# Layer 0 of a two-layer decoder trunk: other accumulator banks for memory and pooling products, weight splits and reciprocals in other places of their queues, column sums between matmuls

## The chip, the cores and the metric

One Trainium2 chip, eight cores. Every core runs the same program on its own slice of tokens, with no exchange between cores. The metric is the device time in microseconds of the slowest core.

## The reference, cut to what matters

The model has 1024 tokens of width 1024 and two layers. Layer 0 is:

```
h = rms_norm(x, g0);  z = h @ w_in            # 768 main columns, 256 memory columns
y_main = pool(z_main)                         # causal means over 2, 4, 8, 16 tokens, minus z, then @ w_pool
kv = rms_norm(mem, gm) @ w_mem_kv             # 256 memory rows: keys and values for 4 heads
y_mem = softmax(q k^T / 8) v                  # q = z_mem
y = concat(y_main, y_mem) @ w_out;  x = x + rms_norm(y, g1)
h = rms_norm(x, g2);  y = (silu(h @ w_gate) * (h @ w_up)) @ w_down;  x = x + rms_norm(y, g3)
```

Layer 1 has the same frame with dilated attention in place of the pooling. The change touches layer 0 only, up to the start of its feed-forward block.

## The kernel before, in words

Each core computes 592 token columns (1024 for the input projection), features on the 128 partitions. To keep fp32 accuracy, each operand is split into a high part (XH, HH, WH) and a low part (XL, HL, WL), and each product is three matmuls: high by high, high by low, low by high (`step`, lines 519 to 527). A weight of 128 x 1024 comes by DMA into one of six ring slots (WR), ScalarE (ACT) copies it into WH, and VectorE (DVE) subtracts to get WL: two instructions a weight, called a split below.

The work is a list of jobs (`plan_jobs`, lines 93 to 168), one weight tile each, in the order in which TensorE (PE) runs them: two memory queries (`in` 6 and 7), the first pooled tile (`in` 3), two memory keys (`memk`), two halves of the memory values (`memv`), five more pooled tiles, six pooling products (`pool`), eight output products (`out`), two memory keys for layer 1, then `gate` and `up` tiles. A job names the PSUM banks that it accumulates in, and the engine that reads them ("a" ACT, "d" DVE). `pair(n)` and `single(n)` deal the banks out in turn. Before its first matmul a job waits in `begin` (line 508) for its low weight and for the last reader of its banks (BANK_FREE).

Each engine walks the same list in order, with its own queue of instructions, and nothing overtakes. ACT and DVE put the split of job j + LOOK (LOOK is 4) at the head of their part of job j, by `weights_hi` and `weights_lo`:

```
weights_lo(j + (LOOK + 1 if j in LAST else LOOK))     # DVE, line 1571
weights_hi(j + (LOOK + 1 if j in LAST else LOOK))     # ACT, line 1142
```

The first round (lines 1573 to 1599 on DVE): for each `in` job DVE moves the product out of its banks into ZB (line 1579). Behind `in` 7 it makes the reciprocals RCM and RC of the memory rows' norms (1584, 1585), which PE turns into rows (`norm_rows`, 607), and it selects the core's query columns QM. Then come the first key products KM (line 1335), and for each pooled tile the sums TS over windows (1371), the pooled tile (1381), its selection (1355), and between them the softmax of the memory attention: the maximum (1459), the reciprocal MST of the sums (`mem_inverse`, 1469). ACT does the exponentials (1068) and scales the probabilities; PE does scores (644), transposes (661) and values (672) in slots behind the `in` jobs.

The last pooling products are n = 0 to 5 in banks (0,1), (2,3), (4,5), (0,1), (2,3), (4,5). DVE reads each into HL (1308), and the first output product takes these tiles in the order 3, 4, 5, 2, 0, 1, 6, 7.

At the entry of the feed-forward block PE runs four jobs (gate 0, up 0, gate 1, up 1) together, one tile of 128 features at a time (lines 794 to 815). Ahead of the last tile stand ten matmuls with a right side of one column (`norm_cols_of`, 593 to 602), which sum the squares over the features. ACT takes the roots, DVE the reciprocals, PE turns them into rows, ACT copies these to RSTD, and DVE scales the first gate product into GT (1623), which frees the banks for gate 2.

Of the kernel before, what the change touches and what calls it, by code (L numbers as in the profile page):

```python
# [56 lines left out]
MEM_AFTER = 1  # L57
MIX_K = ((0, 1), (0, 1, 2), (1, 2))
# [34 lines left out]
def plan_jobs():  # L93
# [16 lines left out]
    for m in (6, 7) + POOL_IN:  # L110
        if m == POOL_IN[0]:

            add("in", 0, m, KT, (4, 5), "d")
            for m in range(2):
                add("memk", 0, m, KT, pair(2), "d")
            b = pair(2)
            for c in range(2):
                add("memv", 0, c, 4, b, "a" if c else None)
        else:
            add("in", 0, m, KT, pair(2), "d")  # L120
    turn[0] = 0
    for m in POOL_OUT:
        add("pool", 0, m, 3, pair(3), "d")
    turn[0] = 0
    for m in range(KT):
        add("out", 0, m, KT, pair(3), "a")
# [86 lines left out]
NADD = KT - 2  # L213

# [5 lines left out]
def build(nc, w_all, x_src, x_tok, x_slots, mem_t, mem_tok, pos, gains, consts, masks, out_t):  # L220
    with ExitStack() as ctx:
# [283 lines left out]
        def _(pe):  # L505
# [13 lines left out]
            def step(outs, wh, wl, rh, rl, first, last):  # L519

                for o, r in zip(outs, rh):
                    MM(o, wh, r, start=first, stop=False)  # L522
                for o, r in zip(outs, rl):
                    MM(o, wh, r, start=False, stop=False)  # L524
                for o, r in zip(outs, rh):
                    ins = MM(o, wl, r, start=False, stop=last)  # L526
# [65 lines left out]

            def norm_cols_of(norm, chunks, sums, last, added, adds, squared, squares):
# [35 lines left out]
            def mem_score(l, u):  # L629
                n, a, w = mem_units(l)[u]  # L630
                q = QM0 if l == 0 else QM1
                if u == 0:
# [6 lines left out]
                    pe.wait_ge(read_by["a"], READ[J["memv", l, 1]][1])  # L639
# [25 lines left out]
            def mem_pv(l, u):  # L665
                n, a, w = mem_units(l)[u]
                pt = PTM0 if l == 0 else PTM1
                pe.wait_ge(m_copied, n + 1)
# [73 lines left out]
            for n, m in enumerate((6, 7) + POOL_IN):  # L742
# [3 lines left out]
                if n == 2:  # L746
                    memory_keys(0, 0)

                    pe.wait_ge(rows_copied, 1)
# [7 lines left out]
            for n, m in enumerate(POOL_OUT):  # L757
# [4 lines left out]
                if n in (0, 3, 4):  # L762
                    pe.wait_ge(mix_lo, (3, 5, 6)[(0, 3, 4).index(n)])
                ks = MIX_K[m % 3]
# [30 lines left out]
            for i in range(KT):  # L795
                pe.wait_ge(h_lo, i + 1)
                if i == KT - 1:
                    norm_cols_of(N_X0, slots, SS, SQ[1], ss2, NADD, sq2, KT)
                rh, rl = hcut(i)
                for n, j in enumerate(js):  # L800
# [12 lines left out]
                    ins = step(out0(j), wh[:, i, :], wl[:, i, :], rh, rl, i == 0, i == KT - 1)  # L813
# [152 lines left out]
        def _(act):  # L966
# [173 lines left out]
            for j, o in enumerate(JOBS):  # L1140
                if (o.kind, o.l) != ("up", 1):
                    weights_hi(j + (LOOK + 1 if j in LAST else LOOK))
# [19 lines left out]
                if (o.kind, o.l) == ("out", 0):  # L1162
# [12 lines left out]
                    if o.i == KT - 1:  # L1175
# [5 lines left out]
                        stream(0, slice(0, NS), 8 * 2, lambda k: HH[:, k, :], sq0, ss0)  # L1181
                        root(N_X0, (0, 5))
# [777 lines left out]
```

## Time and profile before

| | us |
|---|---|
| median of 3 runs | 1011.08 (1008.0 to 1024.39) |
| the profiled execution | 1009.76 |
| its span on the slowest core, core 2 | 1008.0 |
| spans of the eight cores | 1002.6 to 1008.0 |

The span runs from the first to the last instruction of a core; the 1.76 us between it and the time of the execution lie around it. Times in rows count from the start of the span. A row of a timeline has the start, the duration, the engine, the line, the operation with output and inputs, and in brackets the idle time before it and what ended that. PEld is the load of the stationary operand, which overlaps the matmul before. The granted clock is 1.00 at 2.4 GHz.

### The profile page before, as it was taken

To read this page: it belongs to the slowest core of one execution; us is meant where nothing else is said; L and a number is where in the kernel's file an instruction comes from. 1 tells how busy PE (TensorE), PEld (TensorE's weight loads), DVE (VectorE), ACT (ScalarE), POOL (GpSimd) and SP (SyncE) were. 2 spreads that over 40 slices of the span, in tenths; PEclk is the share of its full clock that TensorE was granted. 3 is DMA by queue.
4 is the path that set the end of the run, shared out by engine and by line. 5 is a ranking of instruction groups with operands and counts; after the bars stand their busy time and mean duration, and the time that the engine had idled before them with its cause. 6 is when DMAs were issued, how large, how long until landed. Compare 5 with 4: busy or idle time off the path is not lost.

```text
span 1008.0 us, 15504 instructions; the slowest of 8 cores (1002.6 to 1008.0 us)
## 1 busy us (share of the span) xinstructions
PE 953.5 (95%) x6594; PEld 908.1 (90%) x6594; DVE 508.9 (50%) x795; ACT 416.6 (41%) x738; POOL 60.4 (6%) x77
## 2 busy tenths in 40 slices
PE   5969999999999999999999999999989998899996
PEld 4767778999899999999999999999767898899996
DVE  5386875438553321233333332539653306688865
ACT  5754454533432222222221122327245544667662
POOL 0000000210000000000000000110223213000001
PEclk9989999999999999999999999999899997899999
DMA  9931004420422222222222221245111222778773
GB/s 272 324 101 41 16 18 164 162 84 22 137 71 78 84 85 84 85 76 73 82 84 85 84 74 53 100 142 167 63 64 53 73 87 82 230 237 244 235 237 100
DMA packets 33575, 114.77 MB, mean 114 GB/s; under 512 B 3851, under 2 KB 5771, under 8 KB 33035
## 3 DMA queue, kind: packets, MB, share of 16 engines
q1 hardware_dynamic: 32211, 111.32, 34.5%
q10 hardware_dynamic: 1296, 2.47, 0.7%
q8 instruction: 52, 0.85, 0.3%
q14 instruction: 16, 0.13, 0.0%
HBM read 113.05 MB, written 0.72 MB: 113 GB/s over the span
## 4 chain that ended last, share of the span: by engine, by line
PE 83%; DVE 6%; ACT 4%; DMA 3%; SPq 2%; issue 1%; POOL 1%; POOLq 0%; DVEq 0%; ACTq 0%
PE PP L522 19%; PE PP L526 19%; PE PP L524 18%; PE PP L576 10%; PE PP L577 4%; PE PP L561 3%; DMA MT<-in_mem_tok 2%; PE PP L690 1%; SPq L1799 1%; PE PP L919 1%; PE PP L920 1%; PE PP L921 1%; PE PP L719 1%; DVE WL L1320 1%; PE PP L600 1%
## 5 line engine op out<-in xcount | busy, mean ns | idle before, releaser
L1320 DVE TENSOR_TENSOR WL<-WR,WH 128x1024 fp32r<-128x1024 f32 (+2 forms) x178 | 212.9, 1201 | 183.6 <-ACT WH L972 183.1
L972 ACT ACTIVATE WH<-WR 128x1024 fp32r<-128x1024 f32 (+2 forms) x178 | 179.5, 1014 | 67.6 <-DMA WR<-in_w 67.5
L522 PE MATMUL PP<-HH,WH 128*128 128x296 f32 (+1 forms) x880 | 200.8, 305 | 3.1 <-DVE GT L1623 2.4
L526 PE MATMUL PP<-HH,WL 128*128 128x296 f32 (+1 forms) x880 | 198.9, 303 | 0.0
L524 PE MATMUL PP<-HL,WH 128*128 128x296 f32 (+1 forms) x880 | 198.7, 303 | 0.0
L522 PEld LDWEIGHTS PP<-HH,WH 128*128 128x128 f32 x880 | 145.4, 190 | 5.5 <-DVE WL L1320 2.7
L524 PEld LDWEIGHTS PP<-HL,WH 128*128 128x128 f32 x880 | 145.8, 190 | 0.6
L526 PEld LDWEIGHTS PP<-HH,WL 128*128 128x128 f32 x880 | 145.1, 190 | 0.6
L576 PE MATMUL PP<-H,WH 128*128 128x352 f32 x352 | 102.5, 370 | 6.1 <-DVE WL L1320 3.5
L577 PE MATMUL PP<-H,WL 128*128 128x176 f32 x352 | 88.7, 252 | 0.0
L524 PE MATMUL PP<-IL,WH 128*128 128x296 f32 x352 | 76.7, 299 | 0.0
L522 PE MATMUL PP<-IH,WH 128*128 128x296 f32 x352 | 76.5, 299 | 0.0
L526 PE MATMUL PP<-IH,WL 128*128 128x296 f32 x352 | 76.4, 298 | 0.0
L576 PEld LDWEIGHTS PP<-H,WH 128*128 128x128 f32 x352 | 69.8, 198 | 6.6 <-DVE WL L1320 3.7
L577 PEld LDWEIGHTS PP<-H,WL 128*128 128x128 f32 x352 | 70.9, 202 | 0.0
L1719 POOL TENSOR_TENSOR SS<-SS,SQ 128x176 f32<-128x176 f32 (+1 forms) x30 | 30.8, 1028 | 649.2 <-ACT SQ L1012 648.7
L526 PEld LDWEIGHTS PP<-IH,WL 128*128 128x128 f32 x352 | 57.3, 188 | 0.0
L522 PEld LDWEIGHTS PP<-IH,WH 128*128 128x128 f32 x352 | 57.2, 188 | 0.0
L1192 ACT ACTIVATE GT<-GT 128x592 f32<-128x592 f32 x22 | 15.4, 698 | 101.0 <-DVE GT L1623 101.0
L524 PEld LDWEIGHTS PP<-IL,WH 128*128 128x128 f32 x352 | 57.1, 188 | 0.0
L972 ACT ACTIVATE IH<-PRD 128x592 fp32r<-128x592 f32 x22 | 15.4, 699 | 99.8 <-DVE PRD L1626 99.8
L522 PE MATMUL PP<-XH,WH 128*128 128x512 f32 x128 | 42.2, 411 | 12.3 <-DVE XL L1308 12.3
(194 smaller groups left out, 1391.7 us busy)
## 6 DMA issues: line engine op xcount, KB each, us to landing
WR<-in_w SPq DMA_DIRECT2D x172, 512.0 KB, 4.1
WR<-in_w SPq DMA_DIRECT2D x16, 384.0 KB, 3.5
XS<-in_x SPq DMA_DIRECT2D x8, 512.0 KB, 11.5
XT<-in_x_tok SPq DMA_DIRECT2D x8, 512.0 KB, 19.3
X<-in_slots ACTq DMA_DIRECT2D x8, 296.0 KB, 7.5
MR<-in_mem SPq DMA_DIRECT2D x2, 1024.0 KB, 13.7
WR<-in_w SPq DMA_DIRECT2D x6, 192.0 KB, 2.3
MT<-in_mem_tok SPq DMA_DIRECT2D x1, 1024.0 KB, 23.4
```

Of the source, the lines that this page charges most:

```text
L522: MM(o, wh, r, start=first, stop=False)
L524: MM(o, wh, r, start=False, stop=False)
L526: ins = MM(o, wl, r, start=False, stop=last)
L561: ins = MM(o, w, right[:, k, :], start=first and i == 0, stop=final and i == len(order) - 1)
L576: MM(o, wh[:, i, :], both, start=first and i == 0, stop=False)
L577: ins = MM(o[:, 0:NQ], wl[:, i, :], right[:, k, 0, :], start=False, stop=end)
L600: ins = MM(cols[:, c:c + 1], last[:, a:a + P], ONE, start=False, stop=fresh and i == len(chunks) - 1)
L690: ins = MM(bank(4 + g)[0:QT, 0:w], QF[r, m, QT * t:QT * (t + 1)], KF[m][r, :], start=True, stop=True)
L972: return A(dst, src, ACT.Copy, scale=scale)
L1192: A(g, g, ACT.Silu).then_inc(silued, 1)
L1320: V.tensor_tensor(lo[:, 0:w], raw[:, 0:w], as_f32(hi[:, 0:w]), ALU.subtract).then_inc(w_lo_dve, 1)
L1719: G.tensor_tensor(ss, ss, sq[k % 2], ALU.add).then_inc(added, 1)
```

## The change

Banks: the memory keys take bank 7 and bank 0, the values bank 1, the last pooling product banks (6,7), and the output products begin with (4,5). Queues: `look` gives three more jobs a look-ahead of five; the reciprocals of the memory norms stand ahead of the evacuation of `in` 7, and `mem_inverse(0)` ahead of that of the second pooled tile; the splits of gate 2 and up 2 stand behind the loop that makes the normed tiles. PE: the ten one-column matmuls stand one by one between the matmuls of gate 0 of the last two tiles. Waits move with them: the wait for the copied source rows stands ahead of the first key job, that for the values ahead of the first values product, and the last pooling product waits for the last memory output.

```diff
+POOL_PAIR = (0, 1, 2, 0, 1, 3)
+OUT_PAIR = (2, 0, 1, 2, 0, 1, 0, 1)
...
             for m in range(2):
-                add("memk", 0, m, KT, pair(2), "d")
-            b = pair(2)
+                add("memk", 0, m, KT, ((7,), (0,))[m], "d")
             for c in range(2):
-                add("memv", 0, c, 4, b, "a" if c else None)
+                add("memv", 0, c, 4, (1,), "a" if c else None)
+            turn[0] = 1
...
+def look(j):
+
+    if j in LAST or 0 < j <= J["memk", 0, 0]:
+        return LOOK + 1
+    return LOOK
...
-            def step(outs, wh, wl, rh, rl, first, last):
-
-                for o, r in zip(outs, rh):
-                    MM(o, wh, r, start=first, stop=False)
-                for o, r in zip(outs, rl):
-                    MM(o, wh, r, start=False, stop=False)
-                for o, r in zip(outs, rh):
-                    ins = MM(o, wl, r, start=False, stop=last)
+            def step(outs, wh, wl, rh, rl, first, last, between=None):
+
+                n = 0
+                for w, right in ((wh, rh), (wh, rl), (wl, rh)):
+                    for o, r in zip(outs, right):
+                        ins = MM(o, w, r, start=first and n < len(outs), stop=last and n >= 2 * len(outs))
+                        if between and n < 5:
+                            between(n)
+                        n += 1
                 return ins
...
+            def source_cols(part, i):
+
+                a = P * i
+                if part == 0 and i == 0:
+                    pe.wait_ge(ss2, NADD)
+                if part == 1 and i == 0:
+                    pe.wait_ge(sq2, KT)
+                MM(cols_of(N_X0)[:, i:i + 1], (SS, SQ[1])[part][:, a:a + P], ONE, start=False, stop=False)
...
                 if n == 2:
+                    pe.wait_ge(rows_copied, 1)
                     memory_keys(0, 0)
-
-                    pe.wait_ge(rows_copied, 1)
...
+                if POOL_PAIR[n] == 3:
+                    pe.wait_ge(m_out, len(MEM_Q[0]))
...
-                if i == KT - 1:
-                    norm_cols_of(N_X0, slots, SS, SQ[1], ss2, NADD, sq2, KT)
...
+                    part = {(KT - 2, 0): 0, (KT - 1, 0): 1}.get((i, n))
+                    ins = step(out0(j), wh[:, i, :], wl[:, i, :], rh, rl, i == 0, i == KT - 1,
+                               None if part is None else lambda c: source_cols(part, c))
...
                         stream(0, slice(0, NS), 8 * 2, lambda k: HH[:, k, :], sq0, ss0)
+                        weights_hi(J["up", 0, 2])
...
-                    weights_lo(j + (LOOK + 1 if j in LAST else LOOK))
+                    weights_lo(j + look(j))
...
+                    if o.i == 7:
+                        dve.wait_ge(root_done, N_MEM + 1)
+                        V.reciprocal(RCM[:, :], RC[:, 8:10])
+                        V.reciprocal(RC[:, 8:10], RC[:, 8:10]).then_inc(inv_done, 1)
+                    if j == POOL_ROUND[1]:
+                        mem_inverse(0)
...
                     stream(0, N_Y0, Y, slice(0, NS), 8 * 1, 8 * 2)
+                    weights_lo(J["up", 0, 2])
```

Below, WR_64 to WR_69, WL_70 to WL_75 and WH_76 to WH_81 are the six ring slots, so WL_70 here is the low weight of the second values job; ZB_82 and ZB_83 are the two evacuation buffers. DVE's queue at `in` 7, the second memory query, before the change:

```order
L1579 TENSOR_TENSOR ZB_82<-PP,RS 128x1024 [waits mm_done,rows_copied]
L1320 TENSOR_TENSOR WL_75<-WR_69,WH_81 128x1024 [waits w_hi,read_dve]
L1579 TENSOR_TENSOR ZB_83<-PP,RS 128x1024 [waits mm_done]
L1584 RECIPROCAL RCM<-RC 128x2 [waits root_done,read_dve]
L1585 RECIPROCAL RC<-RC 128x2
L1355 SCALAR_TENSOR_TENSOR QM_86<-ZB_82,CN,QM_86 128x352 [waits late_part]
```

and with it:

```order
L1609 TENSOR_TENSOR ZB_82<-PP,RS 128x1024 [waits mm_done,rows_copied]
L1344 TENSOR_TENSOR WL_75<-WR_69,WH_81 128x1024 [waits w_hi,read_dve]
L1344 TENSOR_TENSOR WL_70<-WR_64,WH_76 128x1024 [waits w_hi]
L1602 RECIPROCAL RCM<-RC 128x2 [waits root_done]
L1603 RECIPROCAL RC<-RC 128x2
L1609 TENSOR_TENSOR ZB_83<-PP,RS 128x1024 [waits mm_done]
L1379 SCALAR_TENSOR_TENSOR QM_86<-ZB_82,CN,QM_86 128x352 [waits late_part,read_dve]
```

The two reciprocals have moved ahead of the evacuation into ZB_83, and the split of the second values job has moved ahead of them.

ACT's queue at the entry of the feed-forward block, from the last square of the normed tiles on (WH_78 and WH_79 are those of gate 2 and up 2, GT_98 is gate 0), before:

```order
L1012 ACTIVATE SQ_106<-X 128x592 [waits ss2]
L1001 ACTIVATE RC<-PP,CN 128x5 [waits mm_done]
L1183 ACT_TABLE_LOAD
L972 ACTIVATE RSTD<-PP 128x256 [waits rows_done]
L972 ACTIVATE RSTD<-PP 128x256
L972 ACTIVATE RSTD<-PP 128x80
L972 ACTIVATE WH_78<-WR_66 128x1024 [waits w_in2]
L1192 ACTIVATE GT_98<-GT_98 128x592 [waits read_dve]
```

and with it:

```order
L1035 ACTIVATE SQ_106<-X 128x592 [waits ss2]
L995 ACTIVATE WH_78<-WR_66 128x1024 [waits w_in2]
L995 ACTIVATE WH_79<-WR_67 128x1024 [waits w_in3]
L1024 ACTIVATE RC<-PP,CN 128x5 [waits mm_done]
L1207 ACT_TABLE_LOAD
L995 ACTIVATE RSTD<-PP 128x256 [waits rows_done]
L995 ACTIVATE RSTD<-PP 128x256
L995 ACTIVATE RSTD<-PP 128x80
L1216 ACTIVATE GT_98<-GT_98 128x592 [waits read_dve]
L995 ACTIVATE IH<-PRD_100 128x592 [waits read_dve]
```

Both copies of weights have moved from behind the copies of RSTD to a place ahead of the root.

PE's queue around the last tile of gate 0 (WH_80, WL_74), where SS and SQ_106 are the squares to be summed, before:

```order
L526 MATMUL PP<-HH,WL_71 128x296 x2
L597 MATMUL PP<-CN,SS 128x1 [waits ss2,h_lo]
L597 MATMUL PP<-CN,SS 128x1 x4
L600 MATMUL PP<-CN,SQ_106 128x1 [waits sq2]
L600 MATMUL PP<-CN,SQ_106 128x1 x4
L522 MATMUL PP<-HH,WH_80 128x296 x2
L524 MATMUL PP<-HL,WH_80 128x296 x2
```

and with it, the first of the rows that go on in the same pattern:

```order
L533 MATMUL PP<-HH,WH_80 128x296 [waits h_lo]
L610 MATMUL PP<-CN,SQ_106 128x1 [waits sq2]
L533 MATMUL PP<-HH,WH_80 128x296
L610 MATMUL PP<-CN,SQ_106 128x1
L533 MATMUL PP<-HL,WH_80 128x296
L610 MATMUL PP<-CN,SQ_106 128x1
L533 MATMUL PP<-HL,WH_80 128x296
L610 MATMUL PP<-CN,SQ_106 128x1
```

The five products from SQ_106 now stand one by one behind matmuls of gate 0; those from SS stand likewise in the tile before.

## Rows read from the trace of the kernel before

**Rows 1.** The page: busy us (share of the span) and instructions of each engine

```profile
PE 953.5 (95%) x6594; PEld 908.1 (90%) x6594; DVE 508.9 (50%) x795; ACT 416.6 (41%) x738; POOL 60.4 (6%) x77
```

**Rows 2.** Waits, 0 to 270 us: engine, line, waited for, us, times, longest

```profile
PE PP L607 <- DVE RC L1585: 2.6, 1, 2.6
...
PE PP L522 <- issue: 1.3, 1, 1.3
```

**Rows 3.** Timeline of PE, 48 to 90 us: start, us, engine, line, operation, idle before

```profile
63.50 0.55 PE L624 MATMUL PP<-WH,MH 128*128 128x256 f32 x1 [4.36 <-DVE KM L1335]
...
72.54 1.13 PE L644 MATMUL PP<-KM,QM 64*128 64x256 f32 x8 [1.02 <-ACT VM L972]
...
88.35 1.77 PE L661 MATMUL PP<-CN,PM 128*128 128x128 f32 x8 [2.27 <-ACT PM L972]
```

**Rows 4.** Timeline of DVE, 48 to 103 us

```profile
48.92 1.22 DVE L1579 TENSOR_TENSOR ZB<-PP,RS 128x1024 f32<-128x1024 f32 x1
53.13 1.23 DVE L1320 TENSOR_TENSOR WL<-WR,WH 128x1024 fp32r<-128x1024 f32 x1 [3.00 <-ACT WH L972]
...
67.01 1.22 DVE L1371 TENSOR_TENSOR TS<-ZB 128x1024 f32<-128x1024 f32 x1
...
80.22 1.23 DVE L1320 TENSOR_TENSOR WL<-WR,WH 128x1024 fp32r<-128x1024 f32 x1 [2.94 <-ACT WH L972]
85.12 1.22 DVE L1579 TENSOR_TENSOR ZB<-PP,RS 128x1024 f32<-128x1024 f32 x1 [3.68 <-PE PP L526]
86.38 0.18 DVE L1469 RECIPROCAL MST<-MST 128x4 f32<-128x4 f32 x1
...
102.34 1.22 DVE L1579 TENSOR_TENSOR ZB<-PP,RS 128x1024 f32<-128x1024 f32 x1 [2.19 <-PE PP L526]
```

**Rows 5.** Windows, PE: us, busy (instructions), granted clock, DMA share, GB/s

```profile
56.00:59.00 3.00, 3.00 (x26) 1.00 0.12 48
...
63.50:66.00 2.50, 2.50 (x12) 0.50 0.03 7
...
90.00:92.00 2.00, 2.00 (x6) 0.50 0.04 8
```

**Rows 6.** Timeline of PE, then of DVE, 159 to 166 us

```profile
159.78 0.51 PE L522 MATMUL PP<-PH,WH 128*128 128x296 f32 x2 [1.97 <-DVE HL L1308]
...
163.83 0.43 PE L522 MATMUL PP<-HH,WH 128*128 128x296 f32 x2
164.10 0.43 PE L524 MATMUL PP<-HL,WH 128*128 128x296 f32 x2
...
163.29 1.22 DVE L1320 TENSOR_TENSOR WL<-WR,WH 128x1024 fp32r<-128x1024 f32 x1
164.82 0.83 DVE L1308 SCALAR_TENSOR_TENSOR HL<-PP,GN,HH 128x592 fp32r<-128x592 f32 x1 [0.31 <-ACT HH L972]
```

**Rows 7.** Timeline of PE, then of ACT and of DVE, 251 to 263 us

```profile
251.02 1.17 PE L597 MATMUL PP<-CN,SS 128*128 128x1 f32 x10
252.05 1.25 PE L600 MATMUL PP<-CN,SQ 128*128 128x1 f32 x10
253.16 0.52 PE L522 MATMUL PP<-HH,WH 128*128 128x296 f32 x2
...
259.66 0.83 PE L522 MATMUL PP<-HH,WH 128*128 128x296 f32 x2 [2.43 <-DVE GT L1623]
...
262.73 0.43 PE L522 MATMUL PP<-HH,WH 128*128 128x296 f32 x2
...
255.84 0.79 ACT L972 ACTIVATE RSTD<-PP 128x256 f32<-128x256 f32 x3
...
257.60 1.22 DVE L1320 TENSOR_TENSOR WL<-WR,WH 128x1024 fp32r<-128x1024 f32 x1 [2.85 <-ACT WH L972]
258.75 0.77 DVE L1623 TENSOR_TENSOR GT<-PP,RSTD 128x592 f32<-128x592 f32 x1
```

**Rows 8.** Windows around the transfers: us, granted clock, DMA share, GB/s

```profile
52.00:53.00 1.00, 1.00 0.13 53
```

More of the change, by code:

```diff
@@ L114, in plan_jobs @@
             for m in range(2):
-                add("memk", 0, m, KT, pair(2), "d")
-            b = pair(2)
+                add("memk", 0, m, KT, ((7,), (0,))[m], "d")
             for c in range(2):
-                add("memv", 0, c, 4, b, "a" if c else None)
+                add("memv", 0, c, 4, (1,), "a" if c else None)
+            turn[0] = 1
         else:
             add("in", 0, m, KT, pair(2), "d")
[L121 to L124, printed above, removed]
+    for n, m in enumerate(POOL_OUT):
+        b = 2 * POOL_PAIR[n]
+        add("pool", 0, m, 3, (b, b + 1), "d")
     for m in range(KT):
-        add("out", 0, m, KT, pair(3), "a")
+        b = 2 * OUT_PAIR[m]
+        add("out", 0, m, KT, (b, b + 1), "a")
     for m in range(2):
@@ L638, in mem_score @@
                     pe.wait_ge(read_by["d"], READ[J["memk", l, 1]][1])
-                    pe.wait_ge(read_by["a"], READ[J["memv", l, 1]][1])
+                    if l:
+                        pe.wait_ge(read_by["a"], READ[J["memv", l, 1]][1])
                 else:
@@ L667, in mem_pv @@
                 pt = PTM0 if l == 0 else PTM1
+                if (l, u) == (0, 0):
+                    pe.wait_ge(read_by["a"], READ[J["memv", 0, 1]][1])
                 pe.wait_ge(m_copied, n + 1)
@@ L812, in _ @@
                     wh, wl = weights(j)
-                    ins = step(out0(j), wh[:, i, :], wl[:, i, :], rh, rl, i == 0, i == KT - 1)
+                    part = {(KT - 2, 0): 0, (KT - 1, 0): 1}.get((i, n))
+                    ins = step(out0(j), wh[:, i, :], wl[:, i, :], rh, rl, i == 0, i == KT - 1,
+                               None if part is None else lambda c: source_cols(part, c))
                     if i == KT - 1:
@@ L1141, in _ @@
                 if (o.kind, o.l) != ("up", 1):
-                    weights_hi(j + (LOOK + 1 if j in LAST else LOOK))
+                    weights_hi(j + look(j))
                 if (o.kind, o.l, o.i) == ("in", 0, 6):
@@ L1582, in _ @@
                     if o.i == 7:
-                        dve.wait_ge(root_done, N_MEM + 1)
-                        V.reciprocal(RCM[:, :], RC[:, 8:10])
-                        V.reciprocal(RC[:, 8:10], RC[:, 8:10]).then_inc(inv_done, 1)
                         for n in range(2):
@@ L1589, in _ @@
                     n = POOL_ROUND.index(j)
-                    if n == 1:
-                        mem_inverse(0)
                     if 0 < n < len(MEM_Q[0]):
```

## The prediction

> **What bounds the kernel now.** I read the page first: the tensor engine PE is busy for 95% of the span [rows 1], so the only time to be had is PE's idle time and the time that it runs at the lower of its two clock levels (2.4 GHz is a granted clock of 1.00, 1.2 GHz is 0.50). Next comes the list of waits, cut to the first 270 us, which holds all that the change touches: PE waits 2.6 us for RC and 1.3 us put down to issue [rows 2]. The timeline of PE has the start of the value job behind 4.36 us of waiting for KM [rows 3], and that of VectorE (DVE) says when each of these waits ends and what stands behind it: the 1.3 us end with its first ZB, at 48.92 + 1.22 us [rows 4], which empties the bank that the first memory job wants. The reader should see three places: the memory projections (49 to 90 us), the last pooling product (158 to 165 us) and the entry into the feed-forward block (251 to 263 us).
>
> **Place 1, memory projections and first round.** Two waits lose their cause. The first memory-key job starts in bank 7, not in the bank of the first input product, so the 1.3 us go. The value job has bank 1 for itself, and no longer waits until DVE has read the first key product (the 4.36 us). The 2.6 us for RC stay: the reciprocals now stand ahead of an evacuation of 1.22 us [rows 4], but a weight split as long, WL_70, now stands ahead of them too, and the queue enters this stretch at 53.13 us as before, behind ACT's WH [rows 4]. Two splits from there end near 55.4 us, so the reciprocals end near 55.6 us, the same as now. PE's two idle stretches of 1.3 and 2.6 us become one of 3.9 us.
> PE then runs keys and values without a stop. The value job starts at 63.50 - 4.36 = 59.1 us, and the half clock that followed its wait can go too: 12 matmuls took 2.50 us at 0.50, where 26 took 3.00 us at 1.00 [rows 5], that is 0.21 against 0.12 us. Its 48 matmuls at 0.12 us end at 64.9 us. DVE has both KM done two splits (1.14 us each, its pace back to back) ahead of the window sum at 67.01 us [rows 4], at 64.7 us. So the first scores, now at 72.54 us [rows 3], could start near 65.1 us: PE's lead is 7.4 us.
> It doesn't keep all of that. Up to the first window sum DVE holds the same instructions in another order, back to back from 53.13 us, so this sum stays at 67.0 us, and behind it the maximum, ACT's exponentials and the split at 80.22 us [rows 4]. Here the change acts: the reciprocal of the sums stood behind the evacuation ZB, which waited for PE until 85.12 us, and started at 86.38 us; now it follows the split directly, at 80.22 + 1.14 + 0.14 = 81.5 us. From the reciprocal to PE's transposes, through ACT's scaling, it was 88.35 - 86.38 = 1.97 us [rows 3, 4]. So they start at 83.5 us: **4.9 us** earlier. PE's next round moves by that much. DVE's second round starts only 3.4 us earlier (85.12 to 81.7), but at the end of this round DVE waited 2.19 us for PE [rows 4], more than the missing 1.5, so the 4.9 us stay through the rounds.
> The clock: PE will idle about 1.8 us before the second scores and 3 us behind them. It was at 0.50 at 90 to 92 us after 2.27 us of idle [rows 3, 5], and I take the same loss again. Bounds: 2.5 us (one more stretch at half clock like it, and the queue a little late) to 7.4 us (the whole lead). I take 4.9, worked out row by row.
>
> **Place 2, pooling products.** The last of six products waited 1.97 us for the banks that the third one used, and then ran 18 matmuls in 163.83 - 159.78 = 4.05 us [rows 6]. At full clock two matmuls take 0.27 us (163.83 to 164.10), 18 take 2.46, so the fall cost 1.59 us. In banks 6 and 7 it starts at once; its new wait, for the last memory output, is over, as ACT has copied that before the product before it ends. What is late next is DVE: the first output product needs the low part HL of the last pooling product at its sixth tile. PE would be there at 163.83 + 5 x 0.82 - 3.56 = 164.4 us. HL follows the split at 163.29 us: 163.29 + 1.14 + 0.83 = 165.2 us [rows 6]. That gives back 0.9 us. Sum: 1.97 + 1.59 - 0.9 = **2.7 us**. Bounds: 1.0 (the new wait makes the clock fall again) to 3.6. The other order of banks in the output products meets readers that are done long before: nothing.
>
> **Place 3, entry into the feed-forward block.** PE waited 2.43 us for GT, and then ran at half pace from 259.66 to 262.73 us: 12 matmuls in 3.07 us instead of 6 x 0.27 = 1.64, a loss of 1.43 us [rows 7]. GT stood behind a weight split that waited 2.85 us for its WH, which ACT made only behind the copies of RSTD. Now both splits are made in the time in which ACT and DVE wait for the column sums (some 7 us each). GT then follows the copies, 255.84 + 0.79 us, at about 256.7 instead of 258.75 us: 2.06 us. An idle of about 0.4 us should let the clock stay up: **3.5 us**. Bounds: 2.0 (the clock falls all the same) to 3.9.
>
> **Column sums.** The ten products with a one-column right side, two passes each, took 1.03 + 1.11 = 2.14 us [rows 7], 0.10 us a pass, and the second group shows 0.08 us for the return to other products. Put between matmuls, one of the two passes of each can load its weights under the matmul before it, and the next matmul's own load then shows instead. I count **0 us**, nearest to the 0.10 us a pass; bounds -0.8 (ten returns at 0.08 us with nothing hidden) to +2.1 (all hidden).
> The Trainium skill, TensorE: Matmul & The Clock Gate, LDWEIGHTS (loading the stationary operand), gives a load of 128 columns 107 ns, and its step-by-step part has the engine take a load into a background buffer while a matmul runs. By the first the trace agrees (0.10 us a pass) and interleaving gains next to nothing; by the second, if it covered both passes, the sum would be 2.1 us better.
>
> **Sum.** 4.9 + 2.7 + 3.5 + 0 = 11.1 us. The profiled execution took 1009.76 us, 1.3 us below the median of 1011.08 us: 1009.76 - 11.1 = 998.7 us.
>
> **Rivals.**
> (a) *The whole lead arrives and the column sums hide:* 7.4 in place of 4.9, and 2.1: 998.7 - 2.5 - 2.1 = 994.1 us. For it: both waits on banks are PE's own. Against: DVE's queue has no free time between 53 and 72 us. 12%.
> (b) *The clock takes more back:* the longer idle stretches at place 1 and the 0.9 us at place 2 each start one more fall like those after 88 and 159 us, 1.6 us apiece, and the one at place 3 stays (1.4): 998.7 + 4.6 = 1003.3 us. For it: a fall followed 1.97, 2.27 and 2.43 us of idle. Against: after 2.58 us at 53 to 56 us the clock stayed at 1.00 [rows 5]. 18%. Perfetto Trace Analysis of the Trainium skill, Matmul Optimizations, says that this engine's power follows its use and that matmuls should run back to back; by it the joined stretch of 3.9 us speaks against this change.
> (c) *The change doesn't do what it says:* the reciprocals are no earlier at 55.6 us, and if the later one too stays behind something (its split behind ACT), place 1 gives nothing: 1003.6 us. Against: the order of instructions shows only the split ahead of it. 7%.
> (d) *Slower:* WL_70 ahead of the reciprocals waits for ACT's WH_76, and that for the transfer of job 6. Each microsecond by which this transfer lands after 53 us moves the reciprocals, the evacuation and all rounds one for one. From 11 us on (landing after 64 us) the change costs more than it brings; at 15 us late the time is 998.7 + 15 = 1014 us. Against: at 52 to 53 us the DMA engines are down to a share of 0.13 [rows 8], so all that was asked for had landed. 2%.
>
> **How the numbers follow.** The forecast holds 61%. (a) to (d) take 39%, with (b) and (c) on the slow side of it and still faster than before. The bounds of the terms add up to 2.5 + 1.0 + 2.0 - 0.8 = 4.7 us and 7.4 + 3.6 + 3.9 + 2.1 = 17.0 us, that is 1005.1 and 992.8 us; some 1.3 us lie between a run and the median, and the extremes will not come together, so the range is 993.5 to 1005.5 us. About 2% is what a measurement of this kernel tells from no change, here 20 us, which the largest sum does not reach: faster by over 2% 3%, within 2% 95%, slower 2% (rival d).
>
> **What would show it.** In the profile after: no wait of PE for KM ahead of the value job; the reciprocals near 55.6 us and 81.5 us; transposes of the first round near 83.5 us; no wait ahead of the last pooling product, but one near 0.9 us inside the first output product; GT right behind the copies of RSTD, and a granted clock of 1.00 behind it; the two K tiles with column sums together as long as now. The prediction is wrong if the rounds after 85 us wait for DVE, if the transposes come at 88 us, or if the K tiles with column sums get shorter or longer by more than 1 us.

## The result, and the profile after

The profiled execution of the changed kernel took 998.05 us, against 1009.76 us before; the forecast was 998.7 us. Each kernel ran 14 times; the medians are 1010.54 us (997.58 to 1100.77) after and 1011.32 us before. In nine of the 14 runs of the changed kernel two or four cores had a mean granted clock of 0.957 or less, where the others had 0.975 to 0.989, and set the time (why, no run here settles), and the ratio of changed to before, 0.9936 with a 95% interval of 0.9912 to 0.9961, leaves out six of these nine. The other five took 997.58 to 1001.74 us. A second set, 12 runs of the changed kernel (`changed_again` below), gave a ratio of 0.9911 (0.9874 to 0.9947). So the kernel became faster, by less than the 2% that the chances spoke of. The comparisons below go by stretches of a core's trace, as medians over the eight cores.

The page after, busy time of each engine. It answers to [rows 1], and PE has 5.8 us less work time. Its instructions are the same number, so I read this as less time at the lower clock (mean granted clock 0.972 on core 2 before, 0.979 on core 1 after):

```profile
PE 947.7 (95%) x6594; PEld 902.5 (91%) x6594; DVE 508.7 (51%) x795; ACT 416.4 (42%) x738; POOL 60.5 (6%) x77
```

The two executions received the memory tensor at different times (ACT's first MH, the first step that needs it, starts at 42.58 us on core 2 before and at 45.24 us on core 1 after). So the first three lines of this table count from that MH:

| stretch, us (median of 8 cores) | before | after | after, second profile |
|---|---|---|---|
| first MH to the memory norm rows | 12.96 | 12.71 | 12.73 |
| first MH to the first scores | 29.36 | 23.96 | 23.14 |
| first MH to the first transposes | 45.20 | 40.40 | 40.39 |
| transposes to the first pooling product | 59.03 | 57.45 | 59.01 |
| first pooling product to the first output product | 16.34 | 12.64 | 12.65 |
| first pooling product to the memory keys of layer 1 | 68.77 | 66.26 | 66.26 |
| memory keys of layer 1 to the first gate product | 11.25 | 10.68 | 10.69 |
| first gate product to RSTD | 28.39 | 28.38 | 28.37 |
| RSTD to the next gate's products | 3.82 | 1.81 | 1.81 |
| from there to the end of the span | 745.67 | 739.99 | 743.42 |

**Place 1.** The timeline of PE after, core 1 (the slowest), 49 to 87 us: start, us, engine, line, operation, idle before. The lines answer to [rows 3].

```profile
57.95 0.69 PE L626 MATMUL PP<-CN,RC 128*128 128x128 f32 x2 [5.06 <-DVE RC L1603]
...
69.00 1.13 PE L664 MATMUL PP<-KM,QM 64*128 64x256 f32 x8
...
81.65 1.14 PE L664 MATMUL PP<-KM,QM 64*128 64x256 f32 x8 [0.16 <-ACT PM L1091]
85.68 1.10 PE L681 MATMUL PP<-CN,PM 128*128 128x128 f32 x8 [2.90 <-ACT PM L995]
```

No wait for KM is left, and the scores have no wait at all. One long wait for RC stands where two were. Windows of the same core: us, busy PE and PEld (instructions), the other engines, granted clock, DMA share, GB/s:

```profile
59.00:62.00 3.00, 3.00 (x16) 3.00 (x15) 2.89 (x8) 2.93 (x5) 0.00 (x0) 0.50 0.00 0
...
252.00:254.00 2.00, 1.66 (x12) 1.69 (x13) 0.97 (x2) 0.86 (x2) 0.00 (x0) 1.00 0.23 81
```

Behind the joined wait the clock is at 0.50, with 16 products in 3 us where 26 ran before [rows 5]. Behind the transposes the cores differ; core 0, where the clock stayed up, and core 1, where it fell (us, busy PE, granted clock, DMA share, GB/s):

```profile
87.00:89.00 2.00, 2.00 (x10) 1.00 0.00 0
87.00:89.00 2.00, 2.00 (x6) 0.50 0.03 8
```

The timeline of DVE, core 1 again, answers to [rows 4]:

```profile
55.40 2.36 DVE L1344 TENSOR_TENSOR WL<-WR,WH 128x1024 fp32r<-128x1024 f32 x2 [2.60 <-ACT WH L995]
57.68 0.16 DVE L1602 RECIPROCAL RCM<-RC 128x2 f32<-128x2 f32 x1
57.76 0.14 DVE L1603 RECIPROCAL RC<-RC 128x2 f32<-128x2 f32 x1
...
69.37 1.22 DVE L1395 TENSOR_TENSOR TS<-ZB 128x1024 f32<-128x1024 f32 x1
...
82.58 1.23 DVE L1344 TENSOR_TENSOR WL<-WR,WH 128x1024 fp32r<-128x1024 f32 x1 [2.94 <-ACT WH L995]
83.72 0.17 DVE L1493 RECIPROCAL MST<-MST 128x4 f32<-128x4 f32 x1
83.81 1.20 DVE L1609 TENSOR_TENSOR ZB<-PP,RS 128x1024 f32<-128x1024 f32 x1
...
99.59 1.23 DVE L1609 TENSOR_TENSOR ZB<-PP,RS 128x1024 f32<-128x1024 f32 x1 [0.83 <-PE PP L533]
```

The reader is to see the order split, split, reciprocals, and 25 us below it split, reciprocal, ZB: the evacuation that used to wait 3.68 us for PE waits for nothing, and the reciprocal goes ahead of it. At 99.59 us DVE still waits for PE (0.83 us, before 2.19), so its rounds do not bind yet.

**Place 2.** PE after, then DVE, 154 to 165 us; they answer to [rows 6]:

```profile
154.84 0.43 PE L533 MATMUL PP<-PH,WH 128*128 128x296 f32 x2
...
157.28 0.44 PE L533 MATMUL PP<-HH,WH 128*128 128x296 f32 x2
...
162.51 0.54 PE L533 MATMUL PP<-HH,WH 128*128 128x296 f32 x2 [0.79 <-DVE HL L1332]
```

```profile
160.50 1.22 DVE L1344 TENSOR_TENSOR WL<-WR,WH 128x1024 fp32r<-128x1024 f32 x1
161.63 0.83 DVE L1332 SCALAR_TENSOR_TENSOR HL<-PP,GN,HH 128x592 fp32r<-128x592 f32 x1
```

The last pooling product takes 157.28 - 154.84 = 2.44 us, and waits for nothing. What the prediction expected late next is late: HL, behind its split, holds PE for 0.79 us.

**Place 3.** PE, ACT and DVE after, 242 to 254 us; they answer to [rows 7]:

```profile
242.44 0.29 PE L533 MATMUL PP<-HH,WH 128*128 128x296 f32 x1
242.57 0.28 PE L610 MATMUL PP<-CN,SS 128*128 128x1 f32 x2
242.71 0.38 PE L533 MATMUL PP<-HH,WH 128*128 128x296 f32 x1
...
244.37 0.43 PE L533 MATMUL PP<-HH,WH 128*128 128x296 f32 x2
...
252.34 0.51 PE L533 MATMUL PP<-HH,WH 128*128 128x296 f32 x2 [0.42 <-DVE GT L1649]
252.69 0.43 PE L533 MATMUL PP<-HL,WH 128*128 128x296 f32 x2
```

```profile
250.53 0.79 ACT L995 ACTIVATE RSTD<-PP 128x256 f32<-128x256 f32 x3
```

```profile
251.42 0.77 DVE L1649 TENSOR_TENSOR GT<-PP,RSTD 128x592 f32<-128x592 f32 x1 [1.98 <-ACT RSTD L995]
```

GT follows RSTD by 0.89 us (2.91 before), PE waits 0.42 us for it in place of 2.43, and the window at 252 us above has a clock of 1.00. The six products of one step with five column sums between them take 244.37 - 242.44 = 1.93 us, against 0.82 without: 1.11 us a group, 2.22 us for both, where the gathered sums took 2.14 [rows 7].

### The profile page after: what moved, and what is told of

It reads as the page before. It is cut to its first block, busy times and chain, and to the rows that moved or that the text cites. A ratio compares the mean times of both kernels' runs of the same rounds, so it can differ in the third digit from the quotient of the medians.

```text
span 996.2 us, 15504 instructions; the slowest of 8 cores (988.3 to 996.2 us)
## 1 busy us (share of the span) xinstructions
PE 947.7 (95%) x6594; PEld 902.5 (91%) x6594; DVE 508.7 (51%) x795; ACT 416.4 (42%) x738; POOL 60.5 (6%) x77
## 4 chain that ended last, share of the span: by engine, by line
PE 81%; DVE 8%; ACT 4%; DMA 3%; SPq 2%; issue 1%; POOL 1%; POOLq 0%; DVEq 0%; ACTq 0%
PE PP L533 54%; PE PP L586 10%; PE PP L587 4%; PE PP L571 3%; DMA MR<-in_mem 2%; DVE WL L1344 1%; PE PP L712 1%; SPq L1825 1%; PE PP L942 1%; PE PP L943 1%; PE PP L944 1%; PE PP L741 1%; SPq L1819 1%; PE PP L727 1%; DVE Y L1427 1%
## 5 line engine op out<-in xcount | busy, mean ns | idle before, releaser
L586 PE MATMUL PP<-H,WH 128*128 128x352 f32 x352 | 99.9, 363 | 6.1 <-DVE WL L1344 3.5
## 6 DMA issues: line engine op xcount, KB each, us to landing
XS<-in_x SPq DMA_DIRECT2D x8, 512.0 KB, 11.7
```

Source lines behind the costliest of these rows:

```text
L586: MM(o, wh[:, i, :], both, start=first and i == 0, stop=False)
```

## The experiments

The theory behind all of them: the change acts in three places that do not touch each other, and in place 1 the path to the transposes runs over DVE's queue, not over the reciprocals of the memory norm. The rivals were those of the prediction, above all (a), the column sums hide, and (b), the clock takes it back. Runs e1 to e9 and e11 have one profiled execution each; executions of the changed kernel alone lie 4 us apart, so the readings go by stretches and not by the total.

**Each part alone, on the kernel before.** `e1_memory_banks` has the banks, with the waits that belong to them:

```diff
-                add("memk", 0, m, KT, pair(2), "d")
-            b = pair(2)
+                add("memk", 0, m, KT, ((7,), (0,))[m], "d")
             for c in range(2):
-                add("memv", 0, c, 4, b, "a" if c else None)
+                add("memv", 0, c, 4, (1,), "a" if c else None)
```

> The kernel before with one part alone: the memory keys in banks 7 and 0, the values in bank 1, and the two waits that go with them; reciprocals and splits stay where they were. Measured from ACT's first copy into MH to PE's first transposes of the first round (45.8 us on core 2 of the kernel before, 40.4 us on core 1 of the changed one). Theory (PE's bank waits made the evacuation of the second pooled tile wait, and DVE's queue is the next bound): the first scores come about 7 us earlier, the wait of 3.7 us of that evacuation for PE goes, the reciprocal of the sums follows the evacuation and starts 1.2 us later than in the changed kernel, and the distance is 41.6 to 42.2 us: the banks carry 3.7 of the 5 us. Rival (the gain comes from the reciprocals and splits that were moved): the distance stays at 45 us or more. Second rival (the banks are all of it): 40.4 us.

Measured: transposes at 42.00 us behind the first MH (45.20 before, 40.40 with the whole change), 1004.21 us in all. PE of this kernel, core 3:

```profile
56.03 0.69 PE L607 MATMUL PP<-CN,RC 128*128 128x128 f32 x2 [4.97 <-DVE RC L1587]
...
67.67 1.13 PE L645 MATMUL PP<-KM,QM 64*128 64x256 f32 x8
80.55 1.13 PE L645 MATMUL PP<-KM,QM 64*128 64x256 f32 x8 [0.39 <-ACT PM L1070]
85.84 1.90 PE L662 MATMUL PP<-CN,PM 128*128 128x128 f32 x8 [4.15 <-ACT PM L974]
```

The banks alone bring the scores about as early as the whole change does (24.17 against 23.96 us behind MH), and 3.2 of the 4.8 us at the transposes (41.60 to 42.66 us over the cores). The rest waits there, 4.15 us, for PM.

`e2_pool_banks`:

```diff
-        add("pool", 0, m, 3, pair(3), "d")
+        b = 2 * POOL_PAIR[n]
+        add("pool", 0, m, 3, (b, b + 1), "d")
```

> The kernel before with the other banks of the pooling and output products alone. Theory: the wait ahead of the last pooling product and the half clock behind it go (first pooling product to first output product 12.6 us in place of 16.4), and 0.8 to 1.1 us come back as a wait for HL inside the first output product, so that from the first pooling product to the first memory key of layer 1 it is 66.2 us in place of 68.8. Rival (DVE's chain of low parts is the bound of this stage, and what PE wins ahead of it is lost inside the first output product): 68 us or more, with a wait for HL of 3 us.

Measured: 12.65 us from the first pooling to the first output product, 66.27 to the memory keys of layer 1, and then 10.69 us in place of 11.25 to the first gate; 1006.9 us in all. So the 2.50 us of place 2 are this part's alone. The 0.56 us behind them are less firm: most cores have either about 10.7 or about 11.25 us there (five and three of e2's eight), and in e5 and e7, with the same banks, four of eight have 11.25 or 11.26 again.

`e3_early_splits`:

```diff
                         stream(0, slice(0, NS), 8 * 2, lambda k: HH[:, k, :], sq0, ss0)
+                        weights_hi(J["up", 0, 2])
...
                     stream(0, N_Y0, Y, slice(0, NS), 8 * 1, 8 * 2)
+                    weights_lo(J["up", 0, 2])
```

> The kernel before with the splits of gate 2 and up 2 placed behind the loop of the normed tiles, and nothing else. Theory: from ACT's copy of RSTD to DVE's GT 0.9 us in place of 2.9, the wait of PE ahead of gate 2 0.4 us in place of 2.4, and the granted clock stays at 1.00 behind it, so that two matmuls of gate 2 start 0.27 us apart at once: 3.4 us in all. Rival (the one-column products ahead of it make the clock fall in any case): the wait goes, the half clock stays, 2.0 us in all.

Measured: GT 0.89 us behind RSTD, the next gate 2.01 us earlier, and its first step at full clock on all eight cores (0.89 to 0.91 us, as in every other profile with the early splits; before it was 1.61 or 1.62 on five of them); from there to the end 743.99 us in place of 745.67. In all 1007.41 us.

`e4_column_sums` takes `source_cols` and the new `step` from the change:

```diff
-                if i == KT - 1:
-                    norm_cols_of(N_X0, slots, SS, SQ[1], ss2, NADD, sq2, KT)
...
+                    part = {(KT - 2, 0): 0, (KT - 1, 0): 1}.get((i, n))
```

> The kernel before with the ten one-column matmuls between the matmuls of gate 0 in the last two tiles, and nothing else. Theory (a one-column matmul is bound by the load of its stationary operand, one of two loads hides, and the next matmul's load then shows): the last two tiles take together as long as before, 8.7 us from the first matmul of the seventh tile to the end of the eighth, within 0.3 us, and a pair of a 296-column matmul and a one-column one takes 0.34 to 0.37 us. Rival (both loads hide under the matmul before): 2 us less. Second rival (each return to other matmuls costs 0.08 us and nothing hides): 0.8 us more. The end of the kernel stays within what the clock does by itself.

Measured: first gate product to RSTD 28.36 us (28.39), next gate 3.82 us behind RSTD as before; 1009.92 us. A step of six products with its five sums, PE, core 1, next to 0.82 us for a step without them:

```profile
248.45 0.29 PE L524 MATMUL PP<-HH,WH 128*128 128x296 f32 x1
248.58 0.28 PE L601 MATMUL PP<-CN,SS 128*128 128x1 f32 x2
...
250.37 0.44 PE L524 MATMUL PP<-HH,WH 128*128 128x296 f32 x2
```

1.92 us, so again 1.10 us for five sums. `e6_columns_back` asks the same from the other side: the changed kernel with the sums gathered again.

```diff
+                if i == KT - 1:
+                    norm_cols_of(N_X0, slots, SS, SQ[1], ss2, NADD, sq2, KT)
...
-                               None if part is None else lambda c: source_cols(part, c))
```

> The changed kernel with the column sums of the feed-forward entry gathered again, twenty products in one place ahead of the last input tile. Theory (a column sum costs its two passes wherever it stands: 2.14 us gathered before, 2.22 us in all between the products): from the first gate product to RSTD 28.4 us as in the changed kernel (median 28.38), wait of gate 2 unchanged at 0.4 us, time within 0.3 us of the changed kernel but for the clock. Rival (the sums between the products are hidden, or keep the clock up): up to 2 us longer from the first gate product to RSTD, or the clock at half speed in the first step of gate 2 (1.6 us in place of 0.9).

Measured: 28.38 us to RSTD, next gate at 1.81 us, its first step at 0.90 us on all cores; 998.10 us. The place of the sums changes nothing, either way.

**Undoing pieces of place 1.** `e7_inverse_back` puts the first reciprocal of the probabilities back behind ZB:

```diff
-                    if j == POOL_ROUND[1]:
-                        mem_inverse(0)
...
                     n = POOL_ROUND.index(j)
+                    if n == 1:
+                        mem_inverse(0)
```

> The changed kernel with one move undone: the first reciprocal of the memory probabilities (MST) stands again behind the evacuation ZB of its round. Theory (the transposes wait for PM, PM for this reciprocal, and it then waits for one ZB of 1.2 us more): from the first MH on ACT to the first transposes 41.6 us in place of 40.4 (median over the cores). Rival (the split of weights in front of both sets it, the reciprocal's place is nothing): 40.4 again.

Measured: 41.64 us, and the wait for PM again 4.07 to 4.16 us on every core; 1001.52 us. That move is worth 1.24 us, the length of the ZB it passed. `e5_no_look` takes the longer look-ahead away:

```diff
-    if j in LAST or 0 < j <= J["memk", 0, 0]:
+    if j in LAST:
```

> The changed kernel without the longer look-ahead of the first memory jobs (weights split as far ahead as in the kernel before). Theory (one split less in front of the memory norm's reciprocals, and that isn't on the path): norm rows at 11.5 us behind the first MH in place of 12.7, transposes 40.4 within 0.3 us, as in the changed kernel. Rival (the look-ahead is what hides the value products' splits): a wait of 1 to 2 us at the value products, and transposes at 41.5 to 42.5.

Measured: rows at 11.60 us, transposes at 40.38; 999.27 us. The look-ahead neither helps nor costs here.

`e11_reciprocals_first` does what the change's words say and its order does not quite do: both reciprocals stand ahead of the two splits.

```diff
             for j, o in enumerate(JOBS):
+                if (o.kind, o.l, o.i) == ("in", 0, 7):
+                    dve.wait_ge(root_done, N_MEM + 1)
+                    V.reciprocal(RCM[:, :], RC[:, 8:10])
+                    V.reciprocal(RC[:, 8:10], RC[:, 8:10]).then_inc(inv_done, 1)
                 if (o.kind, o.l) not in (("gate", 1), ("up", 1)):
                     weights_lo(j + look(j))
```

> The changed kernel with the two reciprocals of the memory norm ahead of the two weight splits that wait for ACT (2.60 us of waiting and 2.4 us of work). Theory (the wait for these reciprocals, 5.06 us and the longest that TensorE has here, isn't on the path: DVE works without a gap up to the first window sums, and the transposes wait for what follows those): norm rows at 7.8 us behind the first MH in place of 12.7, scores at 22.1 in place of 24.0, transposes unchanged at 40.4 within 0.3, time within 0.5 us of the changed kernel. Rival (the long wait is what the change left on the path): transposes at 35.6 to 38.5, time 2 to 5 us below.

Measured: rows at 8.03 us, scores at 21.83, transposes at 40.19; 996.44 us. PE, core 7:

```profile
52.36 0.43 PE L626 MATMUL PP<-CN,RC 128*128 128x128 f32 x2 [0.21 <-DVE RC L1597]
55.80 0.39 PE L643 MATMUL PP<-WH,MH 128*128 128x256 f32 x1 [0.16 <-DVE WL L1344]
66.23 2.08 PE L664 MATMUL PP<-KM,QM 64*128 64x256 f32 x8 [4.47 <-DVE KM L1359]
84.61 1.50 PE L681 MATMUL PP<-CN,PM 128*128 128x128 f32 x8 [2.42 <-ACT PM L995]
```

The longest wait of the kernel after, 5 us, is gone, and the transposes are 0.2 us earlier. The 4.5 us that PE won it spends three lines on, waiting for KM. The time is 1.6 us below 998.05, more than the theory's 0.5, but 0.8 of that lies ahead of the first MH (44.40 us on the slowest core, 45.24 in the changed kernel), in the landing of the memory, where nothing was edited.

**Taking what is left.** `e8_scores_first` puts the first maximum, and on ACT its exponentials, ahead of the window sums and the late selection:

```diff
+                    if n == 0:
+                        mem_score(0, 0)
                     windows(n)
...
-                    if n == 0:
-                        mem_score(0, 0)
```

> The changed kernel with the maximum of the first scores (DVE) and their exponentials (ACT) put ahead of the window sums and the late selection of the first round. Theory (what is left of the transposes' wait, 2.90 us, is a chain that begins late only because the maximum stands behind 8.8 us of window sums): the maximum at the end of the scores, probabilities ready some 8 us earlier, no wait ahead of the transposes, from the first MH to them 37.5 us in place of 40.4. Past them DVE has 0.8 to 0.9 us of slack a round, so 2 to 2.9 us of it still there at the first pooling product; time 2 to 3 us below the changed kernel. Rival (another edge of the first round binds at once, the split of job 6's or 7's weights or ZB): transposes at 39.5 to 40.4, nothing gained; or the clock falls at another place and takes it.

Measured: transposes at 37.97 us, a wait of 0.91 to 0.92 us ahead of them on every core, the first pooling product 57.41 to 57.46 us behind them on all; 995.19 us. DVE, core 7:

```profile
70.29 1.23 DVE L1483 TENSOR_REDUCE MST<-PP 128x4 f32<-128x1024 f32 x1 [0.82 <-PE PP L664]
71.55 0.17 DVE L1484 TENSOR_SCALAR MST<-MST 128x4 f32<-128x4 f32 x1
71.63 1.22 DVE L1395 TENSOR_TENSOR TS<-ZB 128x1024 f32<-128x1024 f32 x1
...
80.47 1.22 DVE L1344 TENSOR_TENSOR WL<-WR,WH 128x1024 fp32r<-128x1024 f32 x1
81.61 0.17 DVE L1493 RECIPROCAL MST<-MST 128x4 f32<-128x4 f32 x1
```

The theory holds but for 0.5 us. The maximum is 8 us earlier, yet the reciprocal keeps its place behind the split at 80.47 us, so 0.9 of the 2.9 us stay.

`e9_low_first` puts the last pooling product's HL ahead of the split of its turn:

```diff
+                lows_first = (o.kind, o.l, o.i) == ("pool", 0, POOL_OUT[-1])
-                if (o.kind, o.l) not in (("gate", 1), ("up", 1)):
+                if (o.kind, o.l) not in (("gate", 1), ("up", 1)) and not lows_first:
...
+                if lows_first:
+                    weights_lo(j + look(j))
```

> The changed kernel with the low half HL of the last pooling product ahead of the weight split that stands in front of it on DVE (1.13 us of its turn). Theory (the 0.79 us that TensorE waits inside the first output product is HL, late by that split): the wait gone, 11.85 us from the first pooling product to the first output product's place of before... the start of that product as in the changed kernel (12.64), and 65.5 us from the first pooling product to the first memory key product of layer 1 in place of 66.26. Rival (HL waits for the high half on ACT and not for the split): wait unchanged, 66.26.

Measured: 65.22 us to the memory keys, no wait inside the first output product; 1000.65 us. DVE, core 6:

```profile
158.97 0.83 DVE L1332 SCALAR_TENSOR_TENSOR HL<-PP,GN,HH 128x592 fp32r<-128x592 f32 x1
160.08 0.83 DVE L1332 SCALAR_TENSOR_TENSOR HL<-PP,GN,HH 128x592 fp32r<-128x592 f32 x1 [0.28 <-ACT HH L995]
160.83 2.35 DVE L1344 TENSOR_TENSOR WL<-WR,WH 128x1024 fp32r<-128x1024 f32 x2
```

So it was the split. The 1.04 us are real in their stretch; in the next one the median is 0.4 us longer (11.08 us to the first gate, 10.68 in the changed kernel), and no run here shows why.

`e12_all` joins e8, e9 and e11, and also moves `mem_inverse(0)` and `mem_probs(0)` straight behind the window sums and the late selection (on ACT and, the last two lines, on DVE):

```diff
-                if j == POOL_ROUND[1]:
-                    mem_probs(0)
...
-                    elif main < len(MEM_Q[0]):
+                    if main < len(MEM_Q[0]):
                         mem_probs(main)
...
-                    if 0 < n < len(MEM_Q[0]):
+                    if n < len(MEM_Q[0]):
                         mem_inverse(n)
```

`changed_again` is the changed kernel beside it.

> The changed kernel with what the runs before pointed to: the reciprocals of the memory norm first on DVE, the first maximum and exponentials ahead of the window sums, the first reciprocal of the probabilities and their scaling straight behind the window sums and the late selection, and the last pooling product's low half (HL) ahead of the weight split of its turn. Theory (the first transposes wait for nothing but what TensorE does in its order): from the first MH to the rows 8.0 us, to the scores 21.8, to the transposes 35.6 to 36.5 in place of 40.4, no idle time ahead of them; the wait inside the first output product (0.79 us) gone, so 11.9 us from the first pooling product to the first output product in place of 12.64; in all 5 us below the changed kernel, 992 to 995 us, ratio to the kernel before 0.982 to 0.986. Rival (DVE's rounds bind from then on, with 0.8 to 0.9 us of slack each): the transposes come early, but products stand still for DVE in the rounds behind them, and the first pooling product gains 2 to 3 us instead of 4 to 5: 994 to 997 us.

> The changed kernel itself, timed once more beside the one above. Theory: 10 to 11 us below the kernel before where no die is held back, ratio 0.989 to 0.991. Rival (half of the first profile's gain was the clock's luck behind gate 2): 6 to 8 us, ratio 0.992 to 0.994.

Measured: the ratio to the kernel before is 0.9889 (0.9832 to 0.9946) for e12 and 0.9911 (0.9874 to 0.9947) for the changed kernel; the intervals overlap, and 0.9889 is above the 0.982 to 0.986 that was expected. The 12 runs of each have medians of 1005.91 and 1005.03 us; the five shortest of e12 took 992.01 to 993.87 us, the six shortest of the changed kernel 996.86 to 998.61. From the first MH to the gate behind RSTD e12 takes 201.72 us, the changed kernel 206.88 in this set and 205.11 in the first profile; so 3.4 to 5.2 us are gained there, where 5 were expected. Behind that gate its profile, of 1007.83 us, is not used, as cores 6 and 7 took at least 13 us more there than the others. From the first pooling to the first output product it is 12.65 us as before, and not 11.9. Transposes stand at 37.25 us. PE of e12, core 2:

```profile
65.84 2.08 PE L664 MATMUL PP<-KM,QM 64*128 64x256 f32 x8 [4.46 <-DVE KM L1357]
80.50 1.14 PE L664 MATMUL PP<-KM,QM 64*128 64x256 f32 x8
81.57 1.09 PE L681 MATMUL PP<-CN,PM 128*128 128x128 f32 x8
...
157.13 0.54 PE L533 MATMUL PP<-HH,WH 128*128 128x296 f32 x2 [1.06 <-DVE HL L1330]
```

Nothing is idle ahead of the transposes any more. They are at 37.25 and not at 36 us, as the clock now falls around the scores, behind the wait for KM (4.46 us here). Eight score products took 2.08 us there and 1.14 us a round later. On cores 5 and 6 the wait was shorter (3.23 and 3.82 us) and the clock fell only at the end of the scores or behind them; their transposes came at 36.88 and 36.84 us, against 37.58 to 38.14 on the four cores with 2.08 us. DVE's rounds did not bind: the first pooling product follows after 57.41 to 57.46 us on every core. On this core HL is late again, for another reason. ACT, core 2:

```profile
154.50 1.06 ACT L995 ACTIVATE WH<-WR 128x1024 fp32r<-128x1024 f32 x1 [1.86 <-DMA WR<-in_w]
155.47 0.74 ACT L995 ACTIVATE HH<-PP,GN 128x592 fp32r<-128x592 f32 x1
```

ACT's split waits 1.86 us for the transfer of its weights, and HH behind it, from which HL is made. On core 7, where the transfer was in time, the wait is gone; four of the eight cores still have one, of 0.25 to 1.06 us. So at this place, on those cores, the next limit behind the waits on banks and queues is a transfer.

## Why the prediction was right, and where its sizes were off

- **Place 1, 4.9 us.** The transposes came 4.80 us earlier, counted from MH, by the path that was worked out: the banks bring 3.2 us (e1), the reciprocal's place 1.24 us (e7), and e11 shows that the wait for RC, though the longest, lies off the path. The 0.4 us between these two and the whole no run assigns. The step "keys and values at 0.12 us without a stop" failed. The joined wait was 5.06 us (4.58 to 5.34 over the cores), not 3.9, and behind it the clock was at 0.50, so the lead at the scores was 5.4 and not 7.4 us. It did not matter, since DVE's window sums end later than either.
- **"The same loss again" behind the transposes.** It held in the second profile (59.01 us to the first pooling product, 59.03 before), but not on five of eight cores in the first, which gives 1.6 us more there. Those five cores are the ones on which PE ran from the first scores to the second without a wait, and then waited 2.76 to 2.88 us; on the other three, as on seven cores of the second profile, it waited 2.89 or 2.90 us, behind a shorter wait ahead of the second scores (0.14 to 0.89 us). In the first profile the three cores with the largest lead are the ones that fell. The shorter wait isn't shown to be the cause: one core of e6 and one of e9 fell behind 2.89 and 2.90 us without it. Behind 0.91 us (e8) and behind no wait (e12) it stayed up on all eight cores, behind 4.15 us (e1) the transposes ran slow on all eight.
- **Place 2, 2.7 us.** 2.51 us in its stretch, with the 0.79 us (0.9 expected) that come back as a wait for HL; another 0.56 us, not in the sum, came later, up to the first gate, in the median of e2 too, but only on half of the cores in e5 and e7.
- **Place 3, 3.5 us.** 2.01 us at the gate as worked out (2.06), and the clock stayed up; e3 gives 1.68 us behind it, where 1.43 was in the sum, from a core on which the clock fell. It fell there on five of eight cores before and on four in e1.
- **Column sums, 0.** +0.08 us in rows, and nothing in e4 and e6. Ten passes cost 1.03 to 1.11 us gathered and 1.11 us between products, so on balance nothing is hidden; whether one load hides and the next product's load then shows, as the prediction has it, the totals can't tell. So rival (a) fell with its second half, and with its first in e11: a lead of PE alone does not move DVE. By the formula in the Trainium skill, TensorE: Matmul & The Clock Gate, LDWEIGHTS (loading the stationary operand), the columns divided by 1.2 in ns, a load of 128 columns is estimated at 107 ns; the trace agrees, with these 0.10 to 0.11 us a pass.
- **Rivals (b), (c), (d).** (b) had a real mechanism: one more fall did come, in the second key job, but off the path. (c) and (d) did not happen: the split ahead of the reciprocals waits 2.60 us for ACT's WH (3.00 before), and ACT makes both copies in a row at 54.26 us without a wait for a transfer. What landed later in the first profile is the memory, on every core, by 0.3 to 3.3 us; it moved the whole place; in the second profile the cores have it from 1.6 us earlier to 2.5 us later.

The parts add up: 4.80 + (2.51 + 0.56) + 2.01 + 1.68 = 11.6 us, and the two profiled executions of the changed kernel took 998.05 and 998.07 us, 11.7 us less than the 1009.76 of before. That both agree so closely with the forecast is in part luck. From the first MH to the gate behind RSTD the forecast has 4.9 + 2.7 + 2.06 = 9.7 us; the medians gained 11.4 us in the first profile (216.46 to 205.11) and 9.6 in the second (206.88). On the slowest cores, which set the times of 1009.76 and 998.05 us, the memory landed 2.7 us later, 10.0 us were gained up to that gate and 4.4 behind it. Behind the gate the profiles without the early splits (before, e1, e2, e4) have medians of 744.7 to 745.7 us, those with them, e12 aside, 743.0 to 744.0, so about 1.5 us there are the change's; the first profile alone has 739.99, and why it had 3 us less was not tried.

## What to carry to other kernels

The longest wait in the list need not be on the path: ask what the engine that releases it will do with its own queue afterwards (e11 took away 5 us of waiting and gained 0.2 at the next meeting point). Where one in-order queue serves several customers, the short instruction that others wait for goes ahead of the long ones that nobody waits for yet; here that order was worth 2.4 us at the scores' maximum, 2.0 at GT and 1.2 at the reciprocal. Taking an idle stretch away pays a second time when the clock would have fallen behind it, so price both, and take the second as uncertain.

## What the runs showed of the hardware that was not expected

The clock did not go by the length of the one wait ahead of it. Behind 2.27 us it fell on seven of eight cores of the kernel before, behind 2.76 to 2.88 us it stayed up on five cores of the changed kernel, and behind 1.8 to 2.0 us in e11 it stayed up on four of five. What PE had done earlier differed, with keys and values without a stop in the changed kernel and three waits in the 20 us ahead of the scores in the kernel before; that this decides is not shown, as one core of the kernel before, with the same waits, stayed up behind 2.27 us. Most falls cost 1.6 us, 59.0 against 57.45 us for the stretch up to the first pooling product; on two cores of the second profile it was 60.17 and 60.25 us. Shortening the wait to 0.92 us or nothing left no fall there (57.41 to 57.46 us on all cores of e8 and e12). The Trainium skill, Perfetto Trace Analysis, Matmul Optimizations, says that this engine scales its power with its use and that matmuls should come back to back in batches; the trace agrees where a fall followed a wait, at about 1.6 us a fall.
